# Every second weight tile of the MLP phase issued from ScalarE's queue

## The chip, the cores and the metric

One Trainium2 chip, all 8 of its cores running the same program on different data. The time is the device time in microseconds of the slowest core of one execution. Each core has TensorE, VectorE, ScalarE, GpSimd and SyncE (SP), and 16 DMA engines that the queues of SP (q1 in the profile) and of ScalarE (q10) both feed.

## What is computed

One layer of a decoder trunk on 256 prompt tokens and 8 samples of 8 tokens, in fp32. Three token mixers, a gated output projection, then the MLP and a final norm:

```
xn = rmsnorm(x, norm_mix)
xl, gl, q, k, v, z, b_raw, a_raw, u_pool, g_lru, g_dn, g_pool = split_cols(xn @ w_in)
...
merged = (sigmoid(g_lru) * (o_lru @ w_br_lru) + sigmoid(g_dn) * (o_dn @ w_br_dn)
          + sigmoid(g_pool) * (o_pool @ w_br_pool))
x = x + merged @ w_out
hm = square(relu(rmsnorm(x, norm_mlp) @ w_up))      # 2048 -> 8192
x = x + hm @ w_down                                 # 8192 -> 2048
y = rmsnorm(x, norm_final)
```

## The kernel before

Each core takes 32 of the 256 prompt tokens and its own 8 sample tokens, 40 rows in all, and reads every weight once. The host cuts all weights into one stream `A["w"]` of 272 tiles of 128 x 2048 fp32 (1 MB each), in the order in which TensorE uses them (`ORDER`, from `stream_order()`). The tiles travel through 8 slots of a ring and, later in the program, through 10 more that are laid over buffers no longer in use: 18 slots. `stream_slots()` works out ahead, for tile i, its slot `s`, how often the slot was used, and `before`, the tile that held the slot last. `tile_used` counts the tiles that TensorE has finished; `ring_full[s]` rises by 16 when a tile has landed.

SP issues all tiles in stream order: `wait_ge(tile_used, before + 1)`, then the DMA of line 377. TensorE's `next_tile()` waits for `ring_full`, multiplies and raises `tile_used`.

The MLP phase is tiles 144 to 271. The hidden width of 8192 is cut into `NPANEL` = 8 up panels of 1,024 columns, named 18 to 25 (`UP + j`), 8 tiles each; each gives 8 down tiles. The order on TensorE is up 0, up 1, down 0, up 2, down 1, ..., up 7, down 6, down 7. `PANEL_END[UP + j]`, the tile count after which up panel j is complete, is 152, 160, 176, 192, 208, 224, 240, 256. In this phase `before` is i - 18. What ScalarE does there, for each j:

- `hidden(j)`, line 688: waits for `tile_used` = `PANEL_END[UP + j]`, and for VectorE to be through with the panel before, and evacuates the panel from PSUM with Relu. VectorE squares it (`hm_ready`).
- `hidden_t(j)`, line 695: waits for `ht_psum`, the panel transposed by TensorE, and copies it out of PSUM (`ht_ready`), which `down(j)` needs.

TensorE's transposes of panel j stand after the second tile of the next up panel (`panel(UP + j, ..., {1: lambda: hidden_t(j - 1)})`), those of the last panel after the second tile of down 6. So `ht_psum` rises for j = 0 at count 154, for j = 1 to 6 at `PANEL_END[UP + j]` + 10, and for j = 7 at 258.

Of the kernel before, what the change touches and what calls it, by code (L numbers as in the profile page):

```python
# [69 lines left out]
BR, OUT, UP = 10, 16, 18  # L70
NPANEL = FF // PANEL
# [29 lines left out]
def stream_ends():  # L101

    ends = {"p": {}, "t": {}, "d": {}}
    for n, (kind, i, _) in enumerate(ORDER):
        ends[kind][i] = n + 1
    return ends["p"], ends["t"], ends["d"]


GROUP_END, PANEL_END, DOWN_END = stream_ends()
# [13 lines left out]
def stream_slots(tiles):  # L123

    first = {i: s for s, i in FIRST_OF.items()}
    free, held, uses, plan = list(range(RING)), {}, {}, []
    for i in range(tiles):
        s = first[i] if i in first else free.pop(0)
        plan.append((s, uses.get(s, 0), held.get(s)))
        uses[s], held[s] = uses.get(s, 0) + 1, i  # L130
        free.append(s)
    return plan
# [14 lines left out]
def build(nc, A):  # L147
    with ExitStack() as ctx:
# [7 lines left out]
        def sb(n):  # L156
            o = place[0]
            place[0] += (4 * n + 31) // 32 * 32
            return at(o, n)
# [13 lines left out]
        ring = [sb(TILE) for _ in range(RING)]  # L173
# [31 lines left out]
        TR0, TI0, AA, TL, G2 = lru(*[2 * NC] * 5)  # L205
        KSQ, N0, N1, N2 = lru(2 * N, 2 * N, 2 * N, 2 * N)
        _, _, _, _, DTX0, DTX1 = lru(2 * N, 2 * N, 2 * N, 2 * N, 256, 256)
        PST, = lru(W)
        DTX = [DTX0, DTX1]
# [34 lines left out]
        def panel_by_channel(bank, rows):  # L244

            return AX[:, 512 * bank:512 * (bank + 1)].rearrange("p (c g x) -> p g c x", c=4, g=2)[:, :, :, 0:rows]

        def groups(t):

            return t.rearrange("p (g c x) -> p g c x", g=2, c=4)  # L250

        def mb(b, lo=0, n=512):
            return MB[:, 512 * b + lo:512 * b + lo + n]
# [4 lines left out]
        def sem(name):  # L258
            return ctx.enter_context(nc.semaphore(name))

        ring_full = [sem(f"ring_full{i}") for i in range(SLOTS)]
# [66 lines left out]
        NTILES = A["w"].shape[0]  # L328
        PLAN = stream_slots(NTILES)


        @block.sync
        def _(sp):
            def load_x(i):
                lo, hi = X_PARTS[i]
                sp.dma_start(XRAW[:, lo * N:hi * N], A["x"][:, lo * N:hi * N]).then_inc(x_loaded[i], 16)

            for i in range(NTILES):
                if i == 0:
                    load_x(0)  # L340
                if i == 1:
                    load_x(1)
                    load_x(2)
                    load_x(3)
                s, _, before = PLAN[i]
                if before is not None:
                    sp.wait_ge(tile_used, before + 1)
                if s == RING + 1 and before is None:

                    for half in range(2):  # L350
                        sp.wait_ge(dn_sb[half], 7)
                if s == EARLY_SLOT and before is None:
                    sp.wait_ge(aux_free, 16)
                if s == RING + 3 and before is None:

                    for half in range(2):
                        sp.wait_ge(dn_sb[half], 8)
                    sp.wait_ge(o_psum, 1)
                if s == RING and before is None:
                    sp.wait_ge(p_stored, 32)  # L360
                if s == SIN_SLOT and before is None:
                    sp.wait_ge(s_stored, 32)
                if s == LRU_SLOT and before is None:

                    sp.wait_ge(h_ready, 4)
                if s == FRONT_SLOT and before is None:

                    sp.wait_ge(aux_free, 16)
                    sp.wait_ge(u_stored, 48)
                if s == K_SLOT and before is None:  # L370

                    sp.wait_ge(od_psum, 1)
                if s == CONV_SLOT and before is None:

                    sp.wait_ge(conv_done, 12)
                    sp.wait_ge(tail_done, 12)
                sp.dma_start(ring[s][:], A["w"][i]).then_inc(ring_full[s], 16)  # L377
            sp.wait_ge(out_ready[1], 1)
            sp.dma_start(A["y"][0:104, 512:], X1[0:104, 512:]).then_inc(stored, 16)

            sp.wait_ge(stored, 16 * (2 + 2))
            sp.wait_ge(u_stored, 48)
            sp.wait_ge(p_stored, 32)
            sp.wait_ge(s_stored, 32)
# [91 lines left out]
        def _(act):  # L476
# [7 lines left out]
            def root(n, dst, src):  # L484
                act.wait_ge(var_ready, n)
                act.activation(dst, src, ACT.Sqrt).then_inc(root_ready, 1)  # L486

            for i in range(4):
                act.wait_ge(x_loaded[i], 16)
                lo, hi = X_PARTS[i]  # L490
# [190 lines left out]
            def hidden(j):  # L681

                act.wait_ge(tile_used, PANEL_END[UP + j])
                if j:
                    act.wait_ge(hm_ready, j)
                else:
                    act.wait_ge(r2_ready, 1)
                act.activation(HR[0:104, :], mb(2 + j % 2)[0:104, :], ACT.Relu, scale=R2[0:104, :]) \  # L688
                    .then_inc(hr_ready, 1)

            def hidden_t(j):
                act.wait_ge(ht_psum, j + 1)
                if j >= 2:
                    act.wait_ge(tile_used, DOWN_END[j - 2, 1])
                act.activation(groups(HT[j % 2][:]), panel_by_channel(j % 2, NT), ACT.Copy).then_inc(ht_ready, 1)  # L695

            for j in range(NPANEL):
                hidden(j)
                hidden_t(j)
            root(9, TF[0:104, 9:10], TF[0:104, 8:9])  # L700
            act.wait_ge(r3_ready, 1)
            act.activation(X1[0:104, 0:512], X1[0:104, 0:512], ACT.Copy, scale=R3[0:104, :]).then_inc(out_ready[0], 1)
# [1212 lines left out]
```

## Time and profile before

| | before |
|---|---|
| median of 3 runs | 916.8 us (902.62 to 919.92) |
| profiled execution | 900.28 us; its slowest core spans 898.5 us (all cores 893.8 to 898.5) |
| TensorE matmuls busy | 719.4 us, 80% |
| VectorE busy | 261.6 us, 29% |
| ScalarE busy | 94.2 us, 10% |
| GpSimd busy | 109.8 us, 12% |
| moved by DMA | 293.49 MB, mean 327 GB/s |

The share of an engine is its busy time over the span. The profile counts neither waits nor DMA-issuing instructions as busy; the issues have rows of their own, named SPq or ACTq, with the time that the instruction took on the issuing engine and the time from its start until the data had landed.

### The profile page before, as it was taken

The numbers are of one execution on the slowest core, as the hardware profiler recorded it, in microseconds if no ns is written. First come the engines' busy times: TensorE is split into PE (matmuls) and PEld (weight loads), VectorE is DVE, ScalarE is ACT, GpSimd is POOL, SyncE is SP. The second block draws the span as 40 slices with busy tenths as digits, with TensorE's granted clock in tenths as the row PEclk, the third lists the DMA queues.
The fourth block names the chain that finished last, engine by engine and source line by source line (L and its number), as shares of the span: only waits on it lengthen the run. The fifth ranks groups of instructions, "written<-read, shape, count | busy, mean of one in ns | idle before, by whom it ended". The sixth has DMA issues, their size and how long they took to land.

```text
span 898.5 us, 8615 instructions; the slowest of 8 cores (893.8 to 898.5 us)
## 1 busy us (share of the span) xinstructions
PE 719.4 (80%) x3568; PEld 308.3 (34%) x3568; DVE 261.6 (29%) x590; ACT 94.2 (10%) x144; POOL 109.8 (12%) x172
## 2 busy tenths in 40 slices
PE   5999999998899999999979665666566666656664
PEld 4545555554465447655422111111111111111111
DVE  4777635698732331145431100000000000000003
ACT  3132121100000111022320000000000000000000
POOL 1404413404040000545000000000000000000000
PEclk9999999999899999999999999999999999999998
DMA  8999999999999999999999999999999999999993
GB/s 270 327 337 334 338 337 335 335 331 323 326 332 312 337 335 325 333 336 345 325 331 336 343 334 328 341 342 337 320 339 341 342 327 334 343 342 330 335 338 108
DMA packets 44667, 293.49 MB, mean 327 GB/s; under 512 B 7217, under 2 KB 8000, under 8 KB 9556
## 3 DMA queue, kind: packets, MB, share of 16 engines
q1 hardware_dynamic: 39861, 287.61, 95.6%
q10 hardware_dynamic: 4767, 5.33, 1.9%
q8 instruction: 28, 0.46, 0.2%
q14 instruction: 11, 0.09, 0.0%
HBM read 291.22 MB, written 1.70 MB: 326 GB/s over the span
## 4 chain that ended last, share of the span: by engine, by line
DMA 53%; PE 39%; DVE 6%; ACT 1%; issue 1%; SPq 0%; ACTq 0%; DVEq 0%
DMA b<-in_w 53%; PE main L1303 32%; PE aux L1303 6%; DVE b L713 3%; PE aux L1369 1%; DVE b L1022 1%; DVE b L720 1%; DVE b L727 0%; DVE b L716 0%; DVE b L1169 0%; ACT L628 0%; SPq L377 0%; DVE b L873 0%; ACT b L628 0%; ACT b L618 0%
## 5 line engine op out<-in xcount | busy, mean ns | idle before, releaser
L1303 PE MATMUL main<-b,b 128*40 128x512 f32 (+2 forms) x2752 | 652.8, 547 | 166.7 <-DMA b<-in_w 160.7
L1303 PEld LDWEIGHTS main<-b,b 128*40 128x40 f32 (+2 forms) x2752 | 254.5, 139 | 519.4 <-issue 255.4
L713 DVE TENSOR_TENSOR b<-b 104x512 f32<-104x512 f32 (+8 forms) x37 | 22.2, 599 | 327.6 <-ACT b L688 326.2
L713 DVE TENSOR_TENSOR b<-b,b 128x528 f32<-128x528 f32 (+31 forms) x134 | 73.4, 548 | 15.9 <-DMA b<-in_x 9.0
L1303 PE MATMUL aux<-b,b 32*32 32x32 f32 (+15 forms) x670 | 59.3, 282 | 6.4 <-DVEq L1043 3.5
L1303 PEld LDWEIGHTS aux<-b,b 128*128 128x128 f32 (+10 forms) x670 | 40.3, 137 | 40.8 <-issue 28.4
L447 POOL TENSOR_TENSOR b<-b,b 128x534 f32<-128x534 f32 x30 | 43.0, 1432 | 2.4
L444 POOL TENSOR_TENSOR b<-b,b 128x534 f32<-128x534 f32 x10 | 10.7, 1074 | 258.0 <-DVE b L713 229.6
L446 POOL TENSOR_TENSOR b<-b,b 128x534 f32<-128x534 f32 x30 | 33.7, 1122 | 2.4
L713 DVE TENSOR_TENSOR b<-main,b 128x512 f32<-128x512 f32 (+1 forms) x24 | 9.2, 428 | 71.0 <-PE main L1303 71.0
L720 DVE SCALAR_TENSOR_TENSOR b<-b,b 128x534 f32<-128x534 f32 (+9 forms) x39 | 21.1, 561 | 12.7 <-ACT b L628 4.4
L695 ACT ACTIVATE b<-aux 128x320 f32<-128x320 f32 x8 | 3.5, 438 | 197.6 <-PE aux L1369 197.6
L713 DVE TENSOR_TENSOR b<-b,main 104x512 f32<-104x512 f32 x4 | 2.8, 688 | 66.3 <-PE main L1303 66.3
L727 DVE RECIPROCAL b<-b 128x528 f32<-128x528 f32 (+4 forms) x9 | 18.3, 2032 | 11.5 <-ACT b L486 11.5
L688 ACT ACTIVATE b<-main,b 104x512 f32<-104x512 f32 x8 | 5.5, 689 | 132.1 <-PE main L1303 132.1
L720 DVE SCALAR_TENSOR_TENSOR b<-aux,b,b 128x128 f32<-128x128 f32 (+3 forms) x38 | 9.5, 310 | 30.5 <-PE aux L1303 30.4
L1369 PEld LDWEIGHTS aux<-b,b 104*128 104x128 f32 (+2 forms) x98 | 10.1, 142 | 18.9 <-issue 16.8
L486 ACT ACTIVATE b<-b 128x528 f32<-128x528 f32 (+4 forms) x9 | 4.1, 455 | 113.7 <-DVEq L725 113.7
L1369 PE MATMUL aux<-b,b 104*128 104x104 f32 (+2 forms) x98 | 14.8, 273 | 0.1
L618 ACT ACTIVATE b<-aux,b 128x267 f32<-128x267 f32 x16 | 7.7, 486 | 66.8 <-PE aux L1303 66.8
L515 ACT ACTIVATE b<-main,b 104x512 f32<-104x512 f32 (+1 forms) x11 | 7.4, 686 | 66.4 <-PE main L1303 66.4
L713 DVE TENSOR_TENSOR b<-aux,b 128x512 f32<-128x512 f32 (+5 forms) x12 | 6.8, 574 | 25.5 <-PE aux L1369 14.3
(122 smaller groups left out, 207.8 us busy)
## 6 DMA issues: line engine op xcount, KB each, us to landing
b<-in_w SPq DMA_DIRECT2D x272, 1024.0 KB, 29.6
b<-in_x SPq DMA_DIRECT2D x1, 1056.0 KB, 13.0
b<-in_pool_w ACTq DMA_DIRECT2D x1, 1024.0 KB, 12.0
b<-in_x SPq DMA_DIRECT2D x2, 264.0 KB, 6.4
b<-in_x SPq DMA_DIRECT2D x1, 528.0 KB, 10.8
b<-in_s_in ACTq DMA_DIRECT2D x1, 512.0 KB, 9.7
b<-in_gates ACTq DMA_DIRECT2D x2, 256.0 KB, 54.1
out_p_out<-b ACTq DMA_DIRECT2D x2, 256.0 KB, 11.8
```

The source lines that it names most:

```text
L444: ch.link(pool.tensor_tensor(out, x[:, :, 0:NC], k, ALU.mult))
L446: ch.link(pool.tensor_tensor(tmp, x[:, :, w:w + NC], k, ALU.mult))
L447: ins = pool.tensor_tensor(out, out, tmp, ALU.add)
L515: return act.activation(dst[0:rows, :], mb(2 + n % 2)[0:rows, :], func, scale=scale[0:rows, :])
L618: act.activation(dst, ax((3, 1)[i % 2], 0, NC), ACT.Tanh, scale=0.5, bias=bias).then_inc(gate_evac, 1)
L688: act.activation(HR[0:104, :], mb(2 + j % 2)[0:104, :], ACT.Relu, scale=R2[0:104, :]) \
L713: return dve.tensor_tensor(out, a, b, op)
L720: return dve.scalar_tensor_tensor(out=out, in0=a, scalar=s, in1=b, op0=op0, op1=op1)
L727: link(dve.reciprocal(y, y))
L1022: link(dve.stream_shuffle(rows, g3(D32[:], BL)[:, :, j + 1:BL], [j] * BL))
L1303: return pe.matmul(out, a, b, start=start, stop=stop)
L1369: return pe.transpose(out, src, ident[0:rows, 0:rows])
```

## The change

`by_act(i)` picks the odd tiles whose slot is freed at or after tile 154: the 50 odd tiles from 173 to 271. SP skips them. ScalarE issues them, with the same wait, the same slot and the same semaphore, from a new function `weights(lo, hi)`, which issues the picked tiles with `lo <= before < hi`. It is called around the two evacuations of each panel: before `hidden(j)` for `before` from `PANEL_END[UP + j - 1] + 2` to `PANEL_END[UP + j] - 1`, between `hidden(j)` and `hidden_t(j)` for the next two.

```
+        def by_act(i):
+
+            before = PLAN[i][2]
+            return i % 2 == 1 and before is not None and before >= PANEL_END[UP] + 2
+
...
         @block.sync
...
+                if by_act(i):
+                    continue
                 s, _, before = PLAN[i]
                 if before is not None:
                     sp.wait_ge(tile_used, before + 1)
...
+            def weights(lo, hi):
+
+                for i in range(NTILES):
+                    s, _, before = PLAN[i]
+                    if by_act(i) and lo <= before < hi:
+                        act.wait_ge(tile_used, before + 1)
+                        act.dma_start(ring[s][:], A["w"][i]).then_inc(ring_full[s], 16)
+
             for j in range(NPANEL):
+                if j:
+                    weights(PANEL_END[UP + j - 1] + 2, PANEL_END[UP + j])
                 hidden(j)
+                if j:
+                    weights(PANEL_END[UP + j], PANEL_END[UP + j] + 2)
                 hidden_t(j)
+            weights(PANEL_END[UP + NPANEL - 1] + 2, NTILES)
```

Lines 688 and 695 of before are 695 and 702 of the changed kernel, 377 is 384, and ScalarE's new issues are line 710.

On ScalarE, from the first evacuation of the MLP phase (`b_80` is the panel after Relu, `b_62` and `b_63` the two transposed buffers), before:

```order
L688 ACTIVATE b_80<-main,b_167 104x512 [waits r2_ready,tile_used]
L695 ACTIVATE b_62<-aux 128x320 [waits hidden_psum]
L688 ACTIVATE b_80<-main,b_167 104x512 [waits relu2_ready,tile_used]
L695 ACTIVATE b_63<-aux 128x320 [waits hidden_psum]
L688 ACTIVATE b_80<-main,b_167 104x512 [waits relu2_ready,tile_used]
```

and now, over the first four evacuations and what follows them (the `in_w` rows are tiles 173, 175, 177; 179; and 181 to 187):

```order
L695 ACTIVATE b_80<-main,b_167 104x512 [waits r2_ready,tile_used]
L702 ACTIVATE b_62<-aux 128x320 [waits hidden_psum]
L710 DMA b_134<-in_w 128x2048 [waits tile_used]
L710 DMA b_56<-in_w 128x2048 [waits tile_used]
L710 DMA b_50<-in_w 128x2048 [waits tile_used]
L695 ACTIVATE b_80<-main,b_167 104x512 [waits relu2_ready,tile_used]
L710 DMA b_136<-in_w 128x2048 [waits tile_used]
L702 ACTIVATE b_63<-aux 128x320 [waits hidden_psum]
L710 DMA b_51<-in_w 128x2048 [waits tile_used]
L710 DMA b_140<-in_w 128x2048 [waits tile_used]
L710 DMA b_52<-in_w 128x2048 [waits tile_used]
L710 DMA b_132<-in_w 128x2048 [waits tile_used]
```

The issue of tile 179 (`b_136`, count 162) now stands ahead of the second evacuation of up panel 1, and those of tiles 181 to 187 (counts 164 to 170) behind it.

On SP, from tile 171 on (the names are those of the slots), before:

```order
L377 DMA b_54<-in_w 128x2048 [waits tile_used]
L377 DMA b_55<-in_w 128x2048 [waits tile_used]
L377 DMA b_134<-in_w 128x2048 [waits tile_used]
L377 DMA b_137<-in_w 128x2048 [waits tile_used]
L377 DMA b_56<-in_w 128x2048 [waits tile_used]
L377 DMA b_49<-in_w 128x2048 [waits tile_used]
```

and now:

```order
L384 DMA b_54<-in_w 128x2048 [waits tile_used]
L384 DMA b_55<-in_w 128x2048 [waits tile_used]
L384 DMA b_137<-in_w 128x2048 [waits tile_used]
L384 DMA b_49<-in_w 128x2048 [waits tile_used]
L384 DMA b_131<-in_w 128x2048 [waits tile_used]
```

The rows of tiles 173 (`b_134`) and 175 (`b_56`) are gone from SP, and every second one after them.

## Rows read from the trace of the kernel before

**Rows 1.** Page: DMA by slice, queues (packets, MB, share), chain that ended last.
```profile
DMA  8999999999999999999999999999999999999993
GB/s 270 327 337 334 338 337 335 335 331 323 326 332 312 337 335 325 333 336 345 325 331 336 343 334 328 341 342 337 320 339 341 342 327 334 343 342 330 335 338 108
...
q1 hardware_dynamic: 39861, 287.61, 95.6%
q10 hardware_dynamic: 4767, 5.33, 1.9%
...
DMA 53%; PE 39%; DVE 6%; ACT 1%; issue 1%; SPq 0%; ACTq 0%; DVEq 0%
```

**Rows 2.** Stretches: length, busy by engine (instructions), PE clock, DMA share, GB/s.
```profile
110.00:116.00 6.00, 6.00 (x34) 2.41 (x30) 1.45 (x5) 0.64 (x1) 0.00 (x0) 1.00 1.02 328
...
443.00:458.00 15.00, 10.00 (x48) 2.52 (x44) 10.00 (x28) 8.37 (x11) 0.00 (x0) 1.00 0.99 322
...
595.00:645.00 50.00, 30.84 (x132) 7.04 (x132) 0.69 (x1) 1.13 (x2) 0.00 (x0) 1.00 1.00 330
645.00:695.00 50.00, 31.53 (x134) 7.03 (x132) 0.69 (x1) 1.13 (x2) 0.00 (x0) 1.00 1.00 342
...
545.00:875.00 330.00, 208.03 (x870) 47.04 (x872) 4.15 (x6) 7.20 (x13) 0.00 (x0) 0.99 1.00 336
```

**Rows 3.** Waits of TensorE's matmuls, 545 to 845 us: total, times, longest.
```profile
PE main L1303 <- DMA b<-in_w: 111.3, 93, 2.9
```

**Rows 4.** SP's issues: 93 to 148 us; 545.0 and 545.7; from 541.8; their timeline.
```profile
L377 SPq DMA_DIRECT2D b<-in_w x17: 327/328/328, 93.4 to 148.2; - x17
...
L377 SPq DMA_DIRECT2D b<-in_w x2: 613/4370/8127, 545.0 to 545.7; - x2
...
L377 SPq DMA_DIRECT2D b<-in_w x97: 467/2736/8965, 541.8 to 843.4; - x97
...
DMA to landing us min/median/max: 31.5/33.8/38.0
...
541.83 304.04 SPq L377 DMA_DIRECT2D b<-in_w  x97
```

**Rows 5.** Chain that ended last: start, us, what; the last weight tile.
```profile
887.64 1.94 PE main L1303 x8
```

**Rows 6.** Timeline of TensorE: start, us, instructions, idle before; tile 155.
```profile
526.03 1.92 PE L1303 MATMUL main<-b,b 128*40 128x512 f32 x8 [1.08 <-DMA b<-in_w]
```

**Rows 7.** ScalarE's 1 MB load: issue ns min/median/max, when, and landing.
```profile
L480 ACTq DMA_DIRECT2D b<-in_pool_w x1: 347/347/347, 106.2 to 106.2; - x1
...
DMA to landing us min/median/max: 12.0/12.0/12.0
```

**Rows 8.** Timeline of ScalarE in the MLP phase.
```profile
516.00 0.69 ACT L688 ACTIVATE b<-main,b 104x512 f32<-104x512 f32 x1 [5.42 <-PE main L1303]
...
540.95 0.69 ACT L688 ACTIVATE b<-main,b 104x512 f32<-104x512 f32 x1 [18.12 <-PE main L1303]
573.43 0.44 ACT L695 ACTIVATE b<-aux 128x320 f32<-128x320 f32 x1 [31.80 <-PE aux L1369]
591.53 0.69 ACT L688 ACTIVATE b<-main,b 104x512 f32<-104x512 f32 x1 [17.66 <-PE main L1303]
622.96 0.44 ACT L695 ACTIVATE b<-aux 128x320 f32<-128x320 f32 x1 [30.75 <-PE aux L1369]
...
841.78 0.69 ACT L688 ACTIVATE b<-main,b 104x512 f32<-104x512 f32 x1 [17.55 <-PE main L1303]
848.84 0.44 ACT L695 ACTIVATE b<-aux 128x320 f32<-128x320 f32 x1 [6.38 <-PE aux L1369]
```

**Rows 9.** Groups of instructions, 545 to 888 us: VectorE's squares.
```profile
L713 DVE TENSOR_TENSOR b<-b 104x512 f32<-104x512 f32 x7 | 4.8, 692 | 296.7 <-ACT b L688 296.7
```

**Rows 10.** Timeline of TensorE: the last four weight tiles.
```profile
880.23 1.92 PE L1303 MATMUL main<-b,b 128*40 128x512 f32 x8 [1.04 <-DMA b<-in_w]
...
887.64 1.92 PE L1303 MATMUL main<-b,b 128*40 128x512 f32 x8 [0.53 <-DMA b<-in_w]
```

## The prediction

> **What bounds the kernel now.** Read first the page's DMA line and its queue table [rows 1]: the engines' busy share is in its top tenth in all slices but the first and the last, the rate stays between 312 and 345 GB/s from the second slice to the last but one, and SP's queue q1 takes 95.6% of the 16 engines' time; ScalarE's queue q10 takes 1.9%. The chain that ended last agrees: 53% of it is waiting for weight tiles, 39% TensorE. Then the table of stretches [rows 2]: from 545 to 875 us the DMA share is 1.00 at 336 GB/s, while TensorE is busy 208 of 330 us. TensorE's waits between 545 and 845 us are all on weight tiles: 111.3 us in 93 waits [rows 3]. The MLP phase is paced by bytes: 97 issues of 1 MB in 304.04 us [rows 4] are 3.13 us a tile, against 1.94 us of matmuls [rows 5].
>
> Second, how the tiles are issued. Between 93 and 148 us one issue takes SP 0.328 us. Between 541.8 and 845 us the median is 2.74 us, the longest 8.97, and the 97 issues fill 304.04 us with nothing between them [rows 4]. A tile lands 33.8 us after its issue began, 33.8 / 3.13 = 10.8 tiles. So SP does not wait for slots here: it stands inside its own DMA instructions, with about 11 tiles outstanding, though 18 slots exist. Tile 173 shows it: its slot comes free with tile 155, the fourth tile after the 516.00 us evacuation, whose matmuls start at 526.03 and take 1.92 us [rows 6], so at 528.0; SP begins the issue at 545.7 [rows 4], 17.7 us later. That looks like something to win, but an earlier issue adds no bytes per second: the DMA engines are never without work.
>
> **The change, step by step.**
>
> (a) SP loses 50 of the 272 issues (odd tiles 173 to 271, one in two from there on). They are off its queue at 2.74 us each, 137 us in all, but SP's time is only that of a full queue. Worth nothing while the DMA share is 1.00.
>
> (b) ScalarE gains 50 issues. The nearest price of one that is not blocked is the 0.347 us of the 1 MB tile that ScalarE issued at 106.2 us [rows 7], so 50 x 0.35 = 17.5 us on an engine that is busy 7.2 of 330 us [rows 2]. The upper bound is SP's own price beside a full queue, 2.74 us median. ScalarE must issue one tile per 2 x 3.13 = 6.3 us, so it keeps up at either. I take 0.35: the 18 slots now split into nine for each queue, under the 11 at which SP was held.
>
> (c) What is queued behind an issue on ScalarE: the two evacuations of each 1,024-column panel, L688 and L695. From L688 to the next L695 pass 32.48, 31.43 us (540.95 to 573.43, 591.53 to 622.96) [rows 8], since TensorE turns the hidden tile round only two tiles into the next up panel, ten tiles on. After the hold described in (d), seven issues lie in the six tiles (18.8 us) before the next L688. At 0.35 us they hide; at 2.74 + 0.35 they need 21.6 us and L688 is 3 us late against a slack of 30 us (31.43 less L688's own 0.69 and VectorE's square, 0.69 [rows 8, 9]). At the last panel the gap from L688 to L695 is 7.1 us (841.78 to 848.84), so the slack is 5.7, still over 3. Cost nothing; without that cover, 3 us.
>
> (d) The order on ScalarE does not follow the counts everywhere. After the issue for count 162 stands the second evacuation of panel 19, whose transposes come at count 170, and the issues for 164, 166, 168, 170 stand behind it. They go out together, the first 6 tiles (19 us) late, and so in every later period. TensorE needs that tile 181 eleven counts (34 us) after 170. As a queue that already holds five earlier odd tiles this can be just late for TensorE, but SP's even tiles then take the whole rate and are early. As long as either queue holds a tile the bytes flow, so a wait there is paid back. Cost nothing before the end.
>
> (e) Sharing. When the tile of 106.2 us ran beside SP's queue, it landed in 12.0 us [rows 7], against 6.3 us for half of the rate and 3.1 alone: a fresh queue gets about half, after a start of some microseconds, and jumps SP's backlog of 11 tiles. So at 528 us ScalarE's tile 173, wanted 18 tiles later, takes half of the rate from SP's tiles 156 onwards, which are wanted now. ScalarE's lane runs ahead and SP's becomes the late one; 17.7 us of head start at one tile per 6.3 us are 2.8 tiles, and I take 4 with the jump.
>
> (f) The end. Today the last four tiles start from 880.23 to 887.64, 7.41 / 3 = 2.47 us apart, each waiting for its data [rows 10], and 1.94 us of matmuls follow the last landing. With ScalarE's lane four tiles ahead, SP's last four tiles land alone, 2.47 to 3.13 us apart (I take 2.8), and each releases two tiles of matmuls, 3.88 us. TensorE falls behind by 3 x (3.88 - 2.8) = 3.2 us, and the last landing is followed by two tiles, not one: 1.9 us more. Sum +5.2 us. Bounds: lanes in step (one pair) +1.9, or 0 if the last pair is parted; all nine pairs, 1.9 + 8 x 1.08 = +10.6.
>
> (g) The rate with two queues full. The row nearest to it is 110 to 116 us, in which both queues moved 8 KB rows: 328 GB/s; 443 to 458 us, with smaller transfers on ScalarE's queue, has 322 [rows 2]. The 50 us stretches with SP's queue alone go from 330 to 342. From 528 to 888 us are 360 us; at 328 for 336 they cost 8.8 us, at 322, 15.7 us; at 342 they give back 6.3 us. The slices with almost only SP's queue already scatter from 312 to 345 [rows 1], so the short rows show no loss for certain: I take 0 and keep all three.
>
> Sum: 900.28 (the profiled execution: span 898.5 and 1.8 around it) + 5.2 = 905.5 us. The median of the runs shown, 916.8, lies 16.5 above the profiled execution and the runs spread over 17 us (902.62 to 919.92), more than any term. The forecast is the difference, so against that median it is 916.8 + 5.2 = 922 us.
>
> The Trainium skill, "DMA: Bandwidth & Descriptors", section "Issuing engines are not separate DMA queues", says that DMAs of several issuing engines run on the same 16 engines and interleave, and that a second issuer only saves sequencer time. By it the change would give 0, against +5.2 from (f), which rests on the order in which tiles land; the landing of 12.0 us beside a full queue agrees with the interleaving.
>
> **Rivals.**
> 1. Lanes in step or no effect: 0 to +2, 917 to 919 us. For it: after the first jump both queues hold about nine tiles each and share alike. Against: nothing brings the early lane back, as every odd tile is issued as soon as its slot is free. This is also what the skill's sentence would give.
> 2. Slower by over 2%: two interleaved queues cost rate. For it: the 322 and 328 GB/s rows. Against: both are short, and the share stays at 1.00. At 322 it costs 15.7 + 5.2 = 21, 938 us. It decides for "slower" (18.3 us) once the rate drops by more than 13.1 / 360 = 3.6%, to 324 GB/s.
> 3. Faster: the deeper backlog of 18 tiles evens out the engines. At 342 GB/s -6.3 + 5.2 = -1, 916 us; without the tail's loss 910. Over 2% it would need 355 GB/s, which no slice shows.
> 4. ScalarE is held in its issues while SP stands in its own, up to 8.97 us each. For it: nothing in the trace shows a ScalarE issue while SP is held. The dearest place is the last panel: six issues at 9.3 us are 56 us in six tiles (18.8 us), so L688 is 37 us late against 5.7, TensorE stands for 31 us, and in the 14 tiles after it regains 14 x (3.13 - 1.94) = 17 us. So up to +15, 932 us; at the median of 2.74 us nothing beyond the forecast. The skill's "Perfetto Trace Analysis", section "DMA Instruction — HWDGE (DVE, Sync)", says that the descriptor generator is shared by two sequencers, and that waiting for its lock counts in the instruction. By it this rival would hold as long as SP's own queue is full; no row of this profile shows it.
>
> **How the numbers follow.** Forecast (steps (a) to (g), +3 to +11) 0.55; rival 1 0.20; rival 2 0.10, of which 0.07 over 2%; rival 3 0.10, of which 0.02 over 2%; rival 4 0.05, of which 0.01 over 2%. So faster 0.02, same 0.90, slower 0.08; 2% is about what a measurement of this kernel can tell from no change. The range takes the low run, 902.6, with the lanes in step (902) and the high run, 919.9, with the 10.6 us of nine pairs (931). It leaves out rival 2 in its upper half and rival 3 in a low run, under 2 in 10. The likeliest case's own range around the median is 919 to 928.
>
> **What the profile would show.** Right: DMA share 1.00 and 330 to 342 GB/s from 545 to 875; q10 at about 50 tiles, 58 MB (5.3 now [rows 1] and 50 x 1.05); landing times of about 55 us on SP's queue (nine tiles at 6.3 us) and less on ScalarE's; issues of 0.35 us on ScalarE and soon on SP; the L710 issues in groups of four after each L702 evacuation; at the end TensorE busy without a wait, in pairs of tiles. Wrong: (b) if L710 issues take 2 us or more; (c) if TensorE waits for ScalarE's evacuations; (e) if odd tiles land no earlier before use than even ones; (f) if the last tile's matmuls still start with a landing; (g) if the 50 us stretches leave 330 to 342.

## The result and the profile after

| | before | changed |
|---|---|---|
| median of 10 runs | 905.08 us (899.39 to 920.09) | 908.72 us (904.35 to 972.08) |
| ratio, 95% interval | 1 | 1.0044 (1.0024 to 1.0065) |
| profiled execution, slowest core's span | 898.5 us | 907.0 us |
| bytes, mean rate | 293.49 MB, 327 GB/s | 293.49 MB, 324 GB/s |

The changed kernel is 0.44% slower, 4.0 us (2.2 to 5.9) of 905. A second timing on another chip, told below, gave 1.0054 (1.0040 to 1.0068), 4.9 us. Within 2% it is no change; it is clear of the noise all the same. On some chips a part of the cores took 904 us or more in many executions, whatever the kernel, and the rest 879 to 901; the ratios leave such executions out, and where too few others were left, the mean span of the cores under 900 us, from all executions on that chip, stands in their place.

Lines of the page of the changed kernel, the answers to [rows 1], with the granted clock:

```profile
PEclk9999999999999999999999997979999997777777
DMA  9999999999999999999999999999999999999990
GB/s 264 318 332 336 335 335 328 336 337 325 326 332 318 337 332 328 329 340 340 331 323 336 341 328 339 343 337 331 341 335 336 326 343 339 335 331 339 344 309 26
...
q1 hardware_dynamic: 32661, 235.17, 78.2%
q10 hardware_dynamic: 11967, 57.77, 18.5%
...
PE 57%; DMA 28%; another core or an unknown queue 7%; DVE 6%; ACT 1%; issue 1%; SPq 0%; ACTq 0%; DVEq 0%
```

The 50 tiles moved to q10 (57.77 MB) and the rate did not. The bytes end further ahead of the end of the program: the last slice has 26 GB/s where it had 108. The chain that ended last is now mostly TensorE: 57% where it was 39%, and the clock digits fall from the 25th slice on, which begins at 544 us. The table of stretches of its slowest core (length, busy by engine, clock, DMA share, GB/s) against [rows 2]:

```profile
545.00:595.00 50.00, 30.18 (x108) 6.41 (x108) 0.69 (x1) 1.12 (x2) 0.00 (x0) 0.90 1.00 340
595.00:645.00 50.00, 36.33 (x138) 9.35 (x140) 0.69 (x1) 1.12 (x2) 0.00 (x0) 0.86 0.99 335
...
795.00:845.00 50.00, 37.87 (x132) 9.31 (x130) 0.69 (x1) 1.12 (x2) 0.00 (x0) 0.77 1.00 337
...
545.00:875.00 330.00, 228.27 (x854) 56.45 (x856) 4.85 (x7) 7.87 (x14) 0.00 (x0) 0.86 1.00 337
```

337 GB/s at a share of 1.00, against 336: nothing gained or lost in transport. But the mean granted clock of the 330 us is 0.86 of full, where it was 0.99: for part of the time TensorE runs at the lower of its two levels, and the same matmuls take 228 us for 208.

The issues of both engines (ns min/median/max, first and last, landing), against [rows 4, 7]. The first piece is SP from 545 us, then ScalarE's 50, then the first three of them and SP's one issue that ran while ScalarE made its second:

```profile
L384 SPq DMA_DIRECT2D b<-in_w x53: 327/328/12402, 544.1 to 846.5; - x53
...
DMA to landing us min/median/max: 40.0/53.4/56.6
...
L710 ACTq DMA_DIRECT2D b<-in_w x50: 334/335/1347, 529.4 to 848.6; - x50
...
DMA to landing us min/median/max: 11.2/28.4/34.3
...
L710 ACTq DMA_DIRECT2D b<-in_w x3: 335/347/347, 529.4 to 550.3; - x3
...
L384 SPq DMA_DIRECT2D b<-in_w x1: 4816/4816/4816, 534.6 to 534.6; - x1
```

From about 580 us on SP is no longer held (median 0.328 us for 2.74) and its tiles land after 53.4 us; ScalarE's land after 28.4 (both medians). From 700 to 800 us each queue moves 168 GB/s on this core, half of the rate. The odd lane runs ahead. ScalarE's timeline, against [rows 8]:

```profile
550.75 0.69 ACT L695 ACTIVATE b<-main,b 104x512 f32<-104x512 f32 x1 [26.88 <-PE main L1323]
555.19 0.33 ACTq L710 DMA_DIRECT2D b<-in_w  x1
586.56 0.44 ACT L702 ACTIVATE b<-aux 128x320 f32<-128x320 f32 x1 [35.12 <-PE aux L1389]
586.57 20.20 ACTq L710 DMA_DIRECT2D b<-in_w  x7
606.87 0.69 ACT L695 ACTIVATE b<-main,b 104x512 f32<-104x512 f32 x1 [19.87 <-PE main L1323]
```

One issue, then 31 us in which tiles 181 to 187 wait behind the evacuation L702; then these four within 2 us, and the next three as their tiles are used. And the end, TensorE on the slowest core (core 1) and on core 7, against [rows 10]:

```profile
868.50 4.41 PE L1323 MATMUL main<-b,b 128*40 128x512 f32 x16 [1.24 <-DMA b<-in_w]
874.94 5.64 PE L1323 MATMUL main<-b,b 128*40 128x512 f32 x16 [2.04 <-DMA b<-in_w]
881.02 17.01 PE L1323 MATMUL main<-b,b 128*40 128x512 f32 x64 [0.45 <-DMA b<-in_w]
...
878.63 14.00 PE L1323 MATMUL main<-b,b 128*40 128x512 f32 x64 [2.63 <-DMA b<-in_w]
```

A tile is 8 matmuls, so x16 is a pair, even tile and odd tile: TensorE works in pairs with a gap before each. The last x64 are eight tiles, four pairs, without a wait. On core 7 they take 14.00 us, 1.75 a tile, on core 1 17.01, part of it at the low clock (a mean of 0.81 of full over the 17 us, 1.00 on core 7). SP's last four tiles land at 880.9, 883.3, 885.8 and 888.2 us on core 1, 2.45 us apart; ScalarE's last one landed at 881.3. Each of the four releases a pair, which is 3.5 us of matmuls.

One number carries the comparison below: the **lag**, from the end of the last 8 KB packet of weights in the DMA records to the end of the last main matmul of that core. It leaves out all that disturbs the transport. It is 2.3 us on all eight cores before and 6.0 to 10.2 (mean 8.2) on those of the changed kernel; it is read from one profiled execution, so its growth of 5.9 us need not be the 4.0 us of the ten runs. After it come 8.8 to 9.1 us of norm and store in every kernel.

### The profile page after: what moved, and what is told of

Its sections match the earlier page's. It is cut to its first block, busy times and chain, and to the rows that moved or that the text cites. A ratio compares the mean times of both kernels' runs of the same rounds, so it can differ in the third digit from the quotient of the medians.

```text
span 907.0 us, 8615 instructions; the slowest of 8 cores (900.6 to 907.0 us)
## 1 busy us (share of the span) xinstructions
PE 747.8 (82%) x3568; PEld 320.4 (35%) x3568; DVE 261.6 (29%) x590; ACT 94.0 (10%) x144; POOL 110.3 (12%) x172
## 2 busy tenths in 40 slices
DMA packets 44667, 293.49 MB, mean 324 GB/s; under 512 B 7217, under 2 KB 8000, under 8 KB 9556
## 3 DMA queue, kind: packets, MB, share of 16 engines
q10 hardware_dynamic: 11967, 57.77, 18.5%
## 4 chain that ended last, share of the span: by engine, by line
PE 57%; DMA 28%; another core or an unknown queue 7%; DVE 6%; ACT 1%; issue 1%; SPq 0%; ACTq 0%; DVEq 0%
PE main L1323 50%; DMA b<-in_w 28%; PE aux L1323 5%; DVE b L733 3%; PE aux L1389 1%; DVE b L1042 1%; DVE b L740 1%; DVE b L747 0%; DVE b L736 0%; DVE b L1189 0%; ACT L635 0%; DVE b L893 0%; SPq L341 0%; SPq L384 0%
## 5 line engine op out<-in xcount | busy, mean ns | idle before, releaser
L1323 PE MATMUL main<-b,b 128*40 128x512 f32 (+2 forms) x2752 | 681.8, 577 | 146.4 <-DMA b<-in_w 140.5
L1323 PEld LDWEIGHTS main<-b,b 128*40 128x40 f32 (+2 forms) x2752 | 267.4, 144 | 514.7 <-issue 324.3
L702 ACT ACTIVATE b<-aux 128x320 f32<-128x320 f32 x8 | 3.5, 437 | 199.6 <-PE aux L1389 199.6
L747 DVE RECIPROCAL b<-b 128x528 f32<-128x528 f32 (+4 forms) x9 | 18.3, 2032 | 11.5 <-ACT b L493 11.5
L695 ACT ACTIVATE b<-main,b 104x512 f32<-104x512 f32 x8 | 5.5, 687 | 141.7 <-PE main L1323 141.7
## 6 DMA issues: line engine op xcount, KB each, us to landing
b<-in_w ACTq DMA_DIRECT2D x50, 1024.0 KB, 28.4
b<-in_x SPq DMA_DIRECT2D x1, 1056.0 KB, 13.9
```

The source lines that it names most:

```text
L747: link(dve.reciprocal(y, y))
L1323: return pe.matmul(out, a, b, start=start, stop=stop)
```

## The experiments

Two theories stood first. The end theory is the prediction's: nothing is lost until the end, and there TensorE has work left. The rate theory: two full queues cost bandwidth, in proportion to the tiles moved. Later came the clock. Where a ratio is missing or wide, the lags are read, and a table at the end of the section has the spans of the cores under 900 us.

**The end back on SP's queue.**

```
-            return i % 2 == 1 and before is not None and before >= PANEL_END[UP] + 2
+            return i % 2 == 1 and i < 236 and before is not None and before >= PANEL_END[UP] + 2
```

> The changed kernel, but the 36 tiles from 236 on are all issued by SP again; ScalarE keeps the 32 odd tiles 173 to 235. End theory (the odd lane runs ahead, the last even tiles land alone and each releases two tiles of matmuls): the cost goes, ratio to the kernel before 0.998 to 1.002, the last four tiles start 2.47 us apart again. Rate theory (two full queues cost bandwidth): 32 of 50 tiles keep about 0.64 of the cost, ratio near 1.003, GB/s below the kernel before from 545 to 760 us. The granted clock of the stretch 545 to 760 us should still be below 1 in either.

> The kernel with the tiles from 236 on back on SP's queue once more, on another chip, for its ratio: the first chip's times scattered by several per cent. End theory: 0.999 to 1.001. Rate theory: about 1.003.

> The tiles from 236 on back on SP's queue, again for its ratio: 0.999 to 1.001, lag 2.3 us. If something is lost before the end, 1.002 or more with the same lag.

No ratio on the first chip; 1.0010 (0.9979 to 1.0041) on the second. The lag is 2.2 to 2.3 us on all 24 cores. The third time it stood beside the changed kernel on the same chip, and the profiles of both show all cores alike:

> The changed kernel once more, for comparison on the same chip: ratio 1.004 to 1.007, last landing to end of matmuls 5.5 to 11 us.

| mean over 8 cores | changed | end on SP's queue |
|---|---|---|
| last weight packet landed | 875.4 us | 875.7 us |
| lag | 6.5 (5.4 to 8.4) | 2.3 |
| span | 890.8 (888.2 to 893.4) | 886.9 (884.4 to 888.0) |

The bytes land at the same time within 0.3 us, and the 3.9 us between the spans are the lag's (4.2). Over all executions on that chip the cores under 900 us average 890.9 us in the changed kernel, 886.6 with the end on SP's queue and 886.5 in the kernel before. The clock had fallen in the middle all the same, at full share and 340 GB/s (first row), and the end is that of [rows 10] again, one tile per landing, the last two 2.45 us apart:

```profile
545.00:845.00 300.00, 206.90 (x824) 51.63 (x820) 4.16 (x6) 7.20 (x13) 0.00 (x0) 0.93 1.00 340
...
874.72 1.92 PE L1323 MATMUL main<-b,b 128*40 128x512 f32 x8 [1.88 <-DMA b<-in_w]
877.17 1.92 PE L1323 MATMUL main<-b,b 128*40 128x512 f32 x8 [0.53 <-DMA b<-in_w]
```

So 32 tiles on ScalarE's queue, the start of the second lane, the late batches and a low clock in the middle cost nothing: the cost sits at the end.

**Only the last 18 odd tiles on ScalarE's queue.**

```
-            return i % 2 == 1 and before is not None and before >= PANEL_END[UP] + 2
+            return i % 2 == 1 and i >= 237 and before is not None and before >= PANEL_END[UP] + 2
```

> The changed kernel with only the 18 odd tiles 237 to 271 on ScalarE's queue. End theory: the whole cost stays, +4 to +7 us, ratio 1.004 to 1.008, and a run of six to ten tiles of matmuls without a wait at the end. Rate theory: 18 of 50 tiles, about +1.5 us, ratio 1.0015.

No ratio. The lag is 4.9 to 8.7 us, mean 5.9, and the last run is eight tiles on six of eight cores: a short second lane gives most of the lag of a long one. Such a run and 4 to 7 us are what the end theory expected; in time it is 6.3 us (table below). A cost in proportion to the tiles moved would be about 1.5 us here and 2.6 with the end on SP's queue (0.64 of 4.0), so this and the run before it end the rate theory.

**The changed kernel again, and TensorE in pairs with no second queue.** The first of four kernels on one chip:

> The changed kernel again, to stand beside the next three on the same chip. Ratio 1.002 to 1.007; last landing to the end of the matmuls 6 to 10 us on every core, against 2.3 before.

1.0054 (1.0040 to 1.0068), lag 5.5 to 11.0, mean 8.0.

The pairs are made in the kernel before, on TensorE:

```
                 s, used, _ = PLAN[i]
+                if i >= 174 and i % 2 == 0:
+                    t, again, _ = PLAN[i + 1]
+                    pe.wait_ge(ring_full[t], 16 * (again + 1))
                 pe.wait_ge(ring_full[s], 16 * (used + 1))
```

> The kernel before (SP issues all), but from tile 174 on TensorE waits ahead of each even tile until the odd one after it has landed as well, so it works in pairs with a gap before each, as the changed kernel does. Pair theory: the granted clock falls to 0.85 to 0.95 from 545 us on although no queue has changed, last landing to the end of the matmuls 4.0 us at full clock (2.3 + 1.75) and up to 7 at half, ratio 1.002 to 1.005. If the second queue itself is what costs: ratio 1.000 to 1.002 and clock as before.

1.0026 (1.0011 to 1.0040), +2.3 us. The lag is 4.0 us on all eight cores, 1.7 over the 2.3: the one tile more after the last landing. Stretches of its slowest core and its last pairs:

```profile
595.00:645.00 50.00, 35.07 (x132) 8.93 (x130) 0.69 (x1) 1.12 (x2) 0.00 (x0) 0.88 1.00 338
...
545.00:875.00 330.00, 221.50 (x856) 56.39 (x852) 4.15 (x6) 7.18 (x13) 0.00 (x0) 0.91 1.00 337
...
863.57 5.33 PE L1303 MATMUL main<-b,b 128*40 128x512 f32 x16 [3.38 <-DMA b<-in_w]
869.53 3.63 PE L1303 MATMUL main<-b,b 128*40 128x512 f32 x16 [0.63 <-DMA b<-in_w]
```

No queue was touched, and the granted clock is 0.91 for 0.99 all the same. What brings it down is the rhythm: as many matmuls in as much time, but between 545 and 845 us 50 waits for weight tiles, the longest 4.2 us, instead of 93 waits of 2.9 us at most [rows 3]. The x16 after the 3.38 us gap took 5.33 us, the one after 0.63 took 3.63. The expected 0.85 to 0.95 held (0.89 to 0.92 on the eight cores); the lag at half clock did not show, as the last pairs shown were at full clock.

**SP issues later, one queue.** In the kernel before, SP waits for six, then for ten tiles more:

```
                 if before is not None:
-                    sp.wait_ge(tile_used, before + 1)
+                    later = 6 if before >= PANEL_END[UP] + 2 else 0
+                    sp.wait_ge(tile_used, before + 1 + later)
```

> The kernel before, but in the MLP phase SP issues each tile only once six more tiles have been used, so that it waits for TensorE and not inside its own issues: at most 11 or 12 tiles outstanding, as before. Theory: SP's held issues hid nothing and cost nothing, so earlier issue is worth nothing: ratio 0.999 to 1.001, issues at 0.33 us, landing about 34 us. Rival (the backlog beyond 11 matters): slower by 0.3% or more.

> The kernel before with SP's issues of the MLP phase ten tiles later, at most eight tiles outstanding, so that SP is not held in an issue: 0.33 us each and landing in 22 to 25 us. If held issues and the backlog are worth nothing: ratio 0.999 to 1.001. If a deep backlog evens out the DMA engines: slower, 1.003 or more, and a DMA share under 1.00.

Six: 1.0002 (0.9985 to 1.0018), but SP was still held, 2.74 us median, so half of the expectation failed: twelve tiles outstanding still fill the queue. Ten: issues at 0.328 us and landing after 22.8, on core 0:

```profile
L378 SPq DMA_DIRECT2D b<-in_w x94: 327/328/3202, 544.9 to 842.4; - x94
...
DMA to landing us min/median/max: 20.7/22.8/33.6
```

It has no ratio, but the DMA share was 1.00 at 338 to 340 GB/s on the four cores read, the lag 2.2 to 2.3 on all eight, and the cores under 900 us average 885.3 us where the kernel before has 887.0, so it was not slower. About seven tiles outstanding feed the DMA engines as well as 11 or 18, so neither SP's held issues nor a deeper backlog was worth anything.

**The clock.** Extra matmuls, results unused, keep TensorE at work in the gaps:

```
                 ins.then_inc(tile_used, 1)
+                i = tile_no[0] - 1
+                if 173 <= i < 264 and i % 2 == 1:
+                    for _ in range(6):
+                        mm(ax(2)[0:NT, :], X1T[:, 0:NT], X1T[:, 0:512])
```

> The changed kernel with six matmuls (128x40 by 128x512, into an unused PSUM bank, results unused) after each odd tile 173 to 263, so that TensorE works 1.4 us into each wait for a pair. Output unchanged. Clock theory (the gaps of 2 to 5 us between pairs let the granted clock fall, and the last run of eight tiles is then slow): granted clock back to 0.98 or more, the last run 14.0 us on every core, last landing to the end of the matmuls 5 to 7 us, and 1 to 2 us less than the changed kernel. If the clock does not matter: same as the changed kernel or slower by up to 1.4 us.

1.1339 (1.1323 to 1.1355), +121 us: a failed experiment. I had priced a matmul at 0.24 us, but each of these is two instructions of 0.43 us, x12 in the trace for six, 5.1 us to a pair. The kernel's own matmuls start two at a time, 7 ns apart (for the two halves of a panel's columns, into different rows of a PSUM bank), and the eight instructions of a tile take 1.9 us; the extra ones run one by one. TensorE became the bound (busy 308 of 330 us, share of the DMA engines 0.81). Its clock did rise, to 0.98. With `range(2)`:

> The changed kernel with two extra matmuls (128x40 by 128x512, four instructions, 0.85 us by the measured 0.43 us each) after each odd tile 173 to 263, results unused, instead of six. TensorE then has 3.6 + 0.85 = 4.5 us of work in each 6.3 us. Clock theory: granted clock higher than the changed kernel's 0.86 to 0.90, the last run at full clock (14 to 15 us for eight tiles), lag from the last landing to the end of the matmuls 5 to 7 us on every core, ratio 1.003 to 1.005. If the clock is not raised: as the changed kernel, 1.005 or above.

> The changed kernel with two extra matmuls (results unused) after each odd tile 173 to 263, again for its ratio. On its first chip the last landing was 5.0 to 6.3 us ahead of the end of the matmuls on every core, at full clock, where the changed kernel had 5.5 to 11.0. Clock theory: ratio 1.002 to 1.004, below the changed kernel on this chip by 1 to 3 us. If the clock does not decide: equal to it.

Both expectations count the extra work too low: four instructions of 0.43 us are 1.7 us to a pair, not 0.85 (the trace has x4 in 1.88). There was no ratio either time. The lag was 5.0 to 6.3 and 5.0 to 6.1 us, means 5.6 and 5.5, and the clock 0.95 to 0.99 from 545 to 845 us, at the same two queues; the last run was at full clock on all 16 cores. The last run of core 2, second chip:

```profile
545.00:845.00 300.00, 252.89 (x956) 68.56 (x956) 4.15 (x6) 6.75 (x12) 0.00 (x0) 0.98 1.00 339
...
868.07 13.97 PE L1323 MATMUL main<-b,b 128*40 128x512 f32 x64 [1.17 <-DMA b<-in_w]
```

The spans of cores 2 to 7 (cores 0 and 1 took over 912 us there) average 890.2 us, those of the changed kernel on the same cores 890.8. The changed kernel was itself mostly at full clock at the end there (lag 6.5), so less was to be won than on the chips with a lag of 8. The clock's price is better read within the changed kernel: of its 24 cores in three profiles, the 11 whose last eight tiles took 13.9 to 14.0 us have a mean lag of 6.2, the 13 whose last run was slower (15.3 us and more, 16.3 in the mean, at a granted clock of 0.76 to 0.91 against 1.00) one of 8.7. That is 2.5 us on a core that ends at the low clock, and about as much as its last run is longer (2.3). In time, between the changed kernel and the one with extra matmuls, it was not shown apart: 890.9 and 890.0 us for the cores under 900 us.

**ScalarE's list in true order.**

```
+            work = [(PANEL_END[UP + j], 0, j) for j in range(NPANEL)]
+            work += [(PANEL_END[UP + j] + (10 if 1 <= j < NPANEL - 1 else 2), 1, j) for j in range(NPANEL)]
+            work += [(PLAN[i][2] + 1 + LATER, 2, i) for i in range(NTILES) if by_act(i)]
+            for count, kind, i in sorted(work):
```

Kind 0 is `hidden(i)`, kind 1 `hidden_t(i)`, kind 2 the issue of tile i, and `LATER` is 0.

> The changed kernel with ScalarE's list truly sorted by count: the issues for counts 164 to 170 (and so in each period) stand ahead of the second evacuation, so none goes out late. If the late batch costs time (order theory) this is faster than the changed kernel, ratio 1.000 to 1.002. End theory: ScalarE's queue now never runs dry and its lane gets further ahead, 5 to 6 odd tiles instead of 4, so it is dearer: +5 to +9 us, ratio 1.006 to 1.010.

> The changed kernel with ScalarE's list sorted by count, again for its ratio. On the first chip its last run was 12 to 14 tiles at 1.75 us each and full clock, and its lag 5.1 to 6.8 us. If a longer run costs nothing and a full clock helps, it is equal to or faster than the changed kernel: 1.003 to 1.005. My first end theory (each further pair in the last run costs 1 us) had 1.006 to 1.010.

1.0027 (0.9950 to 1.0105) the first time, no ratio the second. The lead did grow, the last run is 12 to 14 tiles (on one core with a wait of 0.3 us in it), but the lag is 5.1 to 6.8 (mean 6.1) and 6.0 to 7.0 (6.5). Core 2, second chip:

```profile
854.97 24.51 PE L1327 MATMUL main<-b,b 128*40 128x512 f32 x112
```

Fourteen tiles back to back are 1.75 us each. My expectation of 1.006 to 1.010 fell by the lag: three more pairs in the last run add next to nothing at full clock. On this core SP's last seven tiles land 3.56, 3.58, 2.78, 3.49, 2.55 and 2.40 us apart; the earlier ones are about as far apart as a pair is long (3.5 us), and only the last few come faster than TensorE works. Cores 2 to 7 average 889.9 us against the changed kernel's 890.8, so the late batches of the changed kernel cost at most about 1 us, which a single profile does not tell from 0.

**The lanes changed over, and the lanes in step.**

```
-            return i % 2 == 1 and before is not None and before >= PANEL_END[UP] + 2
+            return i % 2 == 0 and before is not None and before >= PANEL_END[UP] + 2
```

and, as a kernel of its own, the sorted list with the odd tiles and

```
-            LATER = 0
+            LATER = 10
```

> The changed kernel with the even tiles 174 to 270 on ScalarE's queue and the odd ones on SP's, so that the late lane carries the last tile of a pair. End theory: one tile of matmuls less after the last landing, 1.9 us less than the changed kernel: +1 to +3 us, ratio 1.001 to 1.003, and landings at the end that each release an odd tile and the even one after it. Rate or order theory: as the changed kernel, 1.004.

> The changed kernel, but ScalarE's list is sorted by count and each of its issues waits for ten more tiles to be used, so that an odd tile is issued 7 tiles (22 us) ahead of its use instead of 17. Lead theory: the odd lane lands only 2 to 3 tiles ahead, few pairs pile up at the end, last landing to end of matmuls 4 to 5 us, ratio 1.001 to 1.003, landing time on ScalarE's queue 10 to 14 us. If the two queues themselves cost: 1.005 as the changed kernel.

With the even tiles on ScalarE's queue (172 to 270, 50 of them, one more than the expectation names) the lag is 3.3 to 5.9, mean 4.3, the lowest of the kernels with two lanes to the end and 1.9 below the 6.2 of the changed kernel at full clock: the last landing is then followed by one tile. The last 40 matmuls on core 2 are five tiles, two pairs and the last tile alone:

```profile
871.11 3.63 PE L1323 MATMUL main<-b,b 128*40 128x512 f32 x16 [0.86 <-DMA b<-in_w]
874.92 8.78 PE L1323 MATMUL main<-b,b 128*40 128x512 f32 x40 [0.17 <-DMA b<-in_w]
```

There is no ratio. Ten tiles later: 1.0038 (0.9986 to 1.0091), ScalarE's tiles land after 14.1 us, and its last one 1.3 us ahead of SP's on core 0, where it was 7 to 8 us ahead in the changed kernel; the lag is 4.7 to 6.7, mean 5.2, with a last run of four to six tiles. As expected, a smaller lead leaves a shorter run; the lag stays, as with the sorted list, above that of one pair (4.0), and the ratio is not in the expected 1.001 to 1.003, though its interval reaches there.

The cores under 900 us, all executions on the chip (the interval is a 95% one, from drawing the executions again; where a kernel ran on several such chips, the last one is shown):

| | cores | mean span, before and this | difference |
|---|---|---|---|
| changed | 32 | 886.5, 890.9 us | +4.4 (3.1 to 5.6) |
| end on SP's queue | 32 | 886.5, 886.6 us | +0.1 (-1.1 to 1.1) |
| only the last 18 odd tiles | 26 | 887.0, 893.3 us | +6.3 (4.0 to 7.9) |
| two extra matmuls | 38 | 886.5, 890.0 us | +3.5 (2.4 to 4.5) |
| list in true order | 42 | 886.5, 891.1 us | +4.5 (3.2 to 5.6) |
| even tiles | 26 | 887.0, 890.3 us | +3.4 (1.0 to 6.3) |
| lanes in step | 42 | 887.0, 891.3 us | +4.4 (3.0 to 5.8) |
| SP ten tiles later | 20 | 887.0, 885.3 us | -1.7 (-2.6 to -0.8) |

So the cost shows in time wherever the second lane reaches the end, and is gone where it does not; between the versions with a lane to the end the intervals overlap. None of the versions was faster than the kernel before by 2%; the one with the end on SP's queue equals it. The 1.7 us of SP alone, ten tiles later, rest on 20 cores of six executions and were not followed up.

## Why the prediction was right or wrong

**What held.** The bound and the sign: bytes set the pace, q10 took 57.8 MB, share 1.00 at 337 GB/s, and the change costs a few microseconds at the end. Step (a), SP's held issues are worth nothing: shown by SP alone with issues ten tiles later, where the share, the rate and the lag stayed. Step (b), 0.35 us an issue: 0.335 in the median, up to 1.35 where four go out together. Step (c), nothing waits for ScalarE: the seven issues go out in 20.2 us ahead of the next L695, L702 follows 31 to 36 us later, and the waits of TensorE name weight tiles, not ScalarE. Step (d), the late batch: there to the row, and at most 1 us. Step (e), the odd lane ahead: first landing 12.0 us after issue, then 28.4 against 53.4, four pairs at the end. The four is partly luck, as the step works out 2.8 and rounds up "with the jump". Step (g), no change of rate.

**What failed.** First the last step of the sum, the level. The predicted time of 922 us added the difference to the median of three runs, 916.8, of which two were high; ten runs of the kernel before have a median of 905.1. The sum from the profiled execution, 905.5, is 3.2 us off the measured 908.7, and 922 is 13 us off, though inside the range. I had two numbers for one kernel, 16.5 us apart; the profiled execution's 900.3 and the run of 902.6 lay together, and that was the better base. Against the level that ten runs give, 922 us would be a change of 17 us, and the measured one is 4.

Second, the sum of step (f), +5.2, is near the 4.0 and 4.9 measured, but partly by luck, as its terms were mis-sized against each other. Its 1.9 us for the second tile of the last pair is 1.7 (lag 4.0 for 2.3). Its 3 x (3.88 - 2.8) = 3.2 us for the pairs that pile up took a pair at twice the 1.94 us of a lone tile and the landings 2.8 us apart. Back to back a pair is 3.5 us, and on the slowest core the landings are 2.45 us apart, so there the term is 3 x (3.5 - 2.45) = 3.2 again, by two errors that cancel. On other cores one of the three gaps is as long as 4.1 us, and over the cores at full clock the pile adds 2.2 (6.2 for 4.0). With seven pairs it adds hardly more, as the earlier landings are about a pair's length apart, so the bound of nine pairs, +10.6, had no ground either.

Third, a term was missing. Step (f) let TensorE run at the clock of before. With pairs and gaps the granted clock of 545 to 875 us fell from 0.99 to 0.86, and where it was low at the end, the lag is 2.5 us longer. On the slowest core the terms add up to the lag: 2.3 + 1.7 + 3.2 and the 3.0 us by which its last eight tiles took longer than 14.0 make 10.2, as measured. In the middle it costs nothing, because there the bytes set the pace.

**The rivals.** Lanes in step or no effect (0 to +2): excluded by the interval's lower end of 2.2 us. This was also the time that the Trainium skill's "DMA: Bandwidth & Descriptors", section "Issuing engines are not separate DMA queues", would give; for bandwidth it agrees with the trace to 1 GB/s, but the order of landing changed, and that had a price. Loss of rate and gain from a deeper backlog: neither, 336 and 337 GB/s. (Rival 3's 355 GB/s is the rate for the 18.3 us alone; with the tail's 5.2 us, which that line takes in, it would be about 360.) ScalarE held: no. At 536.1 us ScalarE's issue took 0.347 us while SP stood in one of 4.8 us that had begun at 534.6. The Trainium skill's "Perfetto Trace Analysis", section "DMA Instruction — HWDGE (DVE, Sync)", has the descriptor generator locked for exclusive use while a DMA instruction uses it. In these rows the second sequencer did not wait for the held first, so whatever held SP did not hold ScalarE; the measurement decides here.

## What to carry to other kernels

Here the share of the DMA engines was 1.00, so the issuing engine that was held in its own issues was a symptom, not a cost, and a second queue changed only the order in which tiles landed. Here two full queues shared alike (168 and 168 GB/s), so a fresh one jumped the backlog of the other; the consumer that needs both in turn then works in bunches, and what it has left after the last landing is added to the end (4 to 5 us here). If a second queue is needed at all, give the last tiles back to one queue, in the order of use.

## What was not expected of the hardware

- The granted TensorE clock depends on how the same work is spread. Single tiles with 93 waits of 2.9 us at most between 545 and 845 us: 0.99. Pairs with 50 waits of up to 4.2 us on the same queue: 0.91. Extra work in the gaps (1.7 us a pair, four instructions of 0.43 us): 0.98.
- A tile's eight matmul instructions take 1.92 us alone and 1.75 us a tile when they follow one another without a wait (64 in 14.00 us, 112 in 24.51).
- SP's queue took about 11 of these 1 MB tiles (33.8 us to landing at 3.13 us a tile) before SP was held in its issues; a ScalarE issue in that time took its usual 0.347 us.
- Seven to eight tiles outstanding (landing after 22.8 us) kept the share at 1.00.
- The last tiles of a core land faster than the rest, 2.4 to 2.5 us apart instead of 3.1, before the change (from 880.2 us on, [rows 10]) and after it. Why was not looked into.
